# Expert rows read back as halves by the sync engine, stores by it too, and another order at the head borders

**Trace summary.** The page is one execution under the profiler, slowest core; times in us unless marked ns, Lnnn a source line. Parts: engine busy times, 40 slices in busy tenths (PEclk is TensorE's granted clock), DMA queues, the critical chain, the costliest instruction groups (busy, mean ns, idle before and its releaser), DMA issues.

```text
span 2451.0 us, 32787 instructions
## 1 busy us (share of the span) xinstructions
PE 2271.6 (93%) x11976; PEld 1899.8 (78%) x11976; DVE 1617.1 (66%) x1407; ACT 1269.2 (52%) x1265; POOL 517.4 (21%) x428
## 2 busy tenths in 40 slices
PE   7899999969999999995999899999979999999991
PEld 4678788858888888884999788888858887887870
DVE  4341423388888888886622554565688888888885
ACT  5522222357777777774422211211457877777862
POOL 1100000012323333331100221223013323322311
PEclk9999999989999999997999999999989999999995
DMA  3411110149999999997422312121179999999985
GB/s 118 152 34 52 45 34 13 36 162 338 369 370 374 372 378 371 381 381 280 124 104 86 110 57 72 62 88 39 64 272 382 373 381 366 366 364 359 371 304 209
DMA packets 135999, 540.08 MB, mean 220 GB/s; under 512 B 29456, under 2 KB 62224, under 8 KB 85248
## 3 DMA queue, kind: packets, MB, share of 16 engines
q1 hardware_dynamic: 101792, 449.11, 49.7%
q0 software_dynamic: 34144, 90.11, 10.2%
HBM read 516.06 MB, written 56.62 MB: 234 GB/s over the span
## 4 chain that ended last, share of the span: by engine, by line
PE 62%; DMA 12%; DVE 9%; ACT 5%; issue 5%; POOL 0%; DVEq 0%; ACTq 0%; SPq 0%; POOLq 0%
PE ps_pj L468 13%; PE ps_pj L470 13%; PE ps_pj L469 13%; DMA raw<-in_moe_w_dram 10%; PE ps_tr L468 6%; PE ps_tr L470 6%; PE ps_tr L469 6%; DVE w_lo L442 4%; ACT w_hi L436 4%; PE ps_tr L1748 1%; PE ps_aux L1383 1%; PE ps_aux L1106 1%; PE ps_tr L1113 1%; PE ps_aux L1769 1%; DVE x_sb L2060 1%
## 5 line engine op out<-in xcount | busy, mean ns | idle before, releaser
L442 DVE TENSOR_TENSOR w_lo<-raw,w_hi 128x2048 fp32r<-128x2048 f32 x424 | 972.1, 2298 | 272.6 <-ACT w_hi L436 268.2
L436 ACT ACTIVATE w_hi<-raw 128x2048 fp32r<-128x2048 f32 x424 | 811.9, 1915 | 350.4 <-DMA raw<-in_moe_w_dram 172.1
L468 PE MATMUL ps_pj<-w_hi,xt_hi 128*128 128x512 f32 x1024 | 411.3, 402 | 5.0 <-DVE xt_lo L1795 4.7
L470 PE MATMUL ps_pj<-w_hi,xt_lo 128*128 128x512 f32 x1024 | 405.9, 396 | 0.0
L469 PE MATMUL ps_pj<-w_lo,xt_hi 128*128 128x512 f32 x1024 | 404.9, 395 | 0.0
L468 PE MATMUL ps_pj<-w_hi,ht_hi 128*128 128x256 f32 x1024 | 294.8, 288 | 2.6 <-ACT v_out L1408 2.6
L469 PE MATMUL ps_pj<-w_lo,ht_hi 128*128 128x256 f32 x1024 | 289.6, 283 | 0.0
L470 PE MATMUL ps_pj<-w_hi,ht_lo 128*128 128x256 f32 x1024 | 289.6, 283 | 0.0
L468 PEld LDWEIGHTS ps_pj<-w_hi,xt_hi 128*128 128x128 f32 x1024 | 194.7, 190 | 48.9 <-DVE xt_lo L1795 5.5
L470 PEld LDWEIGHTS ps_pj<-w_hi,xt_lo 128*128 128x128 f32 x1024 | 193.4, 189 | 45.4
L469 PEld LDWEIGHTS ps_pj<-w_lo,xt_hi 128*128 128x128 f32 x1024 | 194.1, 190 | 42.8
(11 more groups left out here) (270 smaller groups left out, 3270.6 us busy)
## 6 DMA issues: line engine op xcount, KB each, us to landing
raw<-in_moe_w_dram SPq DMA_DIRECT2D x384, 1024.0 KB
raw<-in_sgu_w_in_dram SPq DMA_DIRECT2D x16, 1024.0 KB
raw<-in_gla_w_in_dram SPq DMA_DIRECT2D x8, 1024.0 KB
h_rows<-raw POOLq DMA_DIRECT2D x16, 512.0 KB, 2.9
half<-y_rows POOLq DMA_DIRECT2D x16, 512.0 KB, 4.4
v_rows<-v_out POOLq DMA_DIRECT2D x8, 1024.0 KB, 4.6
raw<-in_sgu_w_out_dram SPq DMA_DIRECT2D x8, 1024.0 KB
v_s<-v_rows POOLq DMA_DIRECT2D x8, 1024.0 KB, 5.6
```

The costliest lines, as they stand in the source:

```text
L436: act.activation(m.w_hi[b % ring][:], m.raw[:, b % RAW, :], ACT.Copy).then_inc(st.hi, 1)
L442: dve.tensor_tensor(m.w_lo[b % ring][:], m.raw[:, b % RAW, :], m.w_hi[b % ring][:].bitcast(F32), ALU.subtract).then_inc(st.split, 1)
L468: pe.matmul(out, hi_l, hi_r, start=first, stop=False)
L470: return pe.matmul(out, lo_l, hi_r, start=False, stop=last)
```

**Timings so far.**

| | before |
|---|---|
| median of 3 runs | 2458.37 us (2456.33 to 2458.55) |
| the profiled execution, its own time | 2452.66 us |
| its span | 2451.0 us |
| granted clock of PE, mean | 0.967 |
| PE busy | 2271.6 us (93%) |
| PE weight loads busy | 1899.8 us (78%) |
| DVE busy | 1617.1 us (66%) |
| ACT busy | 1269.2 us (52%) |
| POOL busy | 517.4 us (21%) |
| chain that ended last, by engine | PE 62%, DMA 12%, DVE 9%, ACT 5%, issue 5% |

**Reference program.**

```python
for i in range(DEPTH):
    j = i // N_MIXERS
    if i % N_MIXERS == 0:
        x = x + gla_mixer(rmsnorm(x, gla_norm[j]), ...)
    else:
        x = x + sgu_mixer(rmsnorm(x, sgu_norm[j]), ...)
    x = x + hier_moe(rmsnorm(x, moe_norm[i]), ...)     # top 2 of 32 experts: y = sum of gate * expert row
return rmsnorm(x, final_norm)

# gla_mixer, per head, chunks of 64:
S_c = diag(exp(B_c)) S_{c-1} + sum_{s in c} (k_s * exp(B_c - b_s)) v_s^T
o_t = q_t S_c
o = rmsnorm(o, head_g) * silu(r);  x += o @ w_out
```

**Modification.** The rows are loaded by SP in both places, as halves (a ring of 3 in the entry, of 6 in the tail), started by a semaphore that POOL raises after the last scatter. SP does it in the entry after three value slices and before the fourth. In the entry the two adds of the next tile stand on both sides of the scaling of this one. The output has 8 slots and is stored by SP. POOL issues the decay load of head 0 ahead of the router's constants, and the decay load ahead of the gain load in every head. In the gate stage, logarithms of tiles 4 to 7 come after the first value tile. In the heads the root and reciprocal are taken for 7 tiles, then for the last; the turn of the first output tile (in the last head, pair) stands in the middle of the last projection, and the last gate's product comes later.

```diff
-    with sp.Fori(0, SLICES // RAW) as i:
-        for k in range(RAW):
-            slot_free(i * RAW + SGU_V_AT + k)
-            sp.dma_start(m.raw[:, k, :].rearrange("p (c n) -> p c n", c=DC),
-                         s_in[:, :, bass.ds(i * (RAW * SLICE) + HALF + k * SLICE, SLICE)]).then_inc(s.w.full[k], LANDED)
+    for k in range(SLICES):
+        if k == 3:
+            sum_loads(sp, m, s, d, 0, HALF_RING, m.half)
+        slot_free(SGU_V_AT + k)
+        sp.dma_start(m.raw[:, k % RAW, :].rearrange("p (c n) -> p c n", c=DC),
+                     s_in[:, :, HALF + k * SLICE:HALF + (k + 1) * SLICE]).then_inc(s.w.full[k % RAW], LANDED)
...
     sp_experts(sp, m, s, d, 1)
+    sum_loads(sp, m, s, d, 1, HALVES_IN, m.halves_in)
+    for t in range(TILES):
+        sp.wait_ge(s.fin, t + 1)
+        sp.dma_start(d.out[0, t * P:(t + 1) * P, :], m.o_out[:, t, :]).then_inc(s.out[t % 4], 16)
...
-def project(pe, s, n, out, stationary, moving):
+def project(pe, s, n, out, stationary, moving, between=None):
...
     for c in range(DC):
+        if c == DC // 2 and between is not None:
+            between()
...
-    for t in range(4, TILES):
-        gate_log(act, m, s, t)
     for t in range(TILES):
         take_v(act, m, s, 0, t)
-        if t < 2:
-            for u in range(2):
-                decay_hi(act, m, s, 4 + 2 * t + u)
         if t in (0, 1, 3, 4):
             u = (0, 2, None, 4, 6)[t]
             decay_exp(act, m, s, u)
             decay_exp(act, m, s, u + 1)
+        if t == 0:
+            for u in range(4, TILES):
+                gate_log(act, m, s, u)
+        if t == 1:
+            for u in range(4, TILES):
+                decay_hi(act, m, s, u)
...
-def heads_pool(pool, m, s, d):
+def heads_pool(pool, m, s, d, first):
     def load(h):
+        pool.dma_start(m.dec[:], d.dec[:, bass.ds(h * DK, DK)].rearrange("(t p) k -> p t k", p=P)).then_inc(s.head_in, 16)
         pool.dma_start(m.head_g[:], d.gla_head_g[0][bass.ds(h, 1), :].partition_broadcast(P)
                        .rearrange("q o n -> q (o n)")).then_inc(s.head_in, 16)
-        pool.dma_start(m.dec[:], d.dec[:, bass.ds(h * DK, DK)].rearrange("(t p) k -> p t k", p=P)).then_inc(s.head_in, 16)
...
+        rows(12 + TILES - 1, TILES - 1, 0, lambda: turn_pair(0) if last_head else turn(0))
         wait_split(pe, s.w, h * 4 + GLA_AT + 3)
         ot = [m.ot_hi, m.ot_lo]
-        if last_head:
-            turn_pair(0)
-        else:
-            turn(0)
...
+        def root(a, b):
+            act.wait_ge(s.o_evac, h * TILES + b + 2)
+            act.activation(m.ostd[:, a:b], m.oss[:, a:b], ACT.Sqrt, scale=1.0 / DV, bias=m.eps[:, 0:1]).then_inc(s.o_std, 1)
...
-        act.wait_ge(s.o_evac, h * TILES + TILES + 2)
-        act.activation(m.ostd[:], m.oss[:], ACT.Sqrt, scale=1.0 / DV, bias=m.eps[:, 0:1]).then_inc(s.o_std, 1)
+            if t == TILES - 2:
+                root(0, TILES - 1)
...
+        if last:
+            pair_hi(0)
+        else:
+            turned_hi(0)
+        root(TILES - 1, TILES)
         gate(TILES - 1)
...
+        def inverse(k, a, b):
+            dve.wait_ge(s.o_std, h * 2 + k + 1)
+            dve.reciprocal(m.orstd[:, a:b], m.ostd[:, a:b]).then_inc(s.head_step, 1)
+            dve.wait_ge(s.head_step, h * 3 + k + 2)
+
+        def last_gate():
+            gate_gain(TILES - 1)
+            inverse(1, TILES - 1, TILES)
+            dve.wait_ge(s.rgh, h * TILES + TILES)
...
+def sum_loads(sp, m, s, d, layer, ring, slots):
+
+    sp.wait_ge(s.rows_out, layer + 1)
     for j in range(TILES * TOP):
         t, k = j // TOP, j % TOP
-        if j >= HALF_RING:
-            pool.wait_ge(s.sum, j - HALF_RING + 1)
+        if j >= ring:
+            sp.wait_ge(s.sum, layer * TILES * TOP + j - ring + 1)
         rows = d.y[k * SEQ + t * P:k * SEQ + (t + 1) * P, :]
-        pool.dma_start(m.half[:, j % HALF_RING, :], rows).then_inc(s.pair_in[j % HALF_RING], 16)
-    pool.wait_ge(s.h, 3 * TILES)
...
+        sp.dma_start(slots[:, j % ring, :], rows).then_inc(s.pair_in[j % ring], 16)
...
+def sum_half(dve, m, s, layer, j, ring, slots):
+
+    t, k = j // TOP, j % TOP
+    slot = j % ring
+    earlier = len(range(slot, TILES * TOP, HALF_RING)) if layer == 1 and slot < HALF_RING else 0
+    dve.wait_ge(s.pair_in[slot], 16 * (earlier + j // ring + 1))
+    if k > 0:
+        dve.wait_ge(s.sum, layer * TILES * TOP + j)
+    dve.scalar_tensor_tensor(m.x[:, t, :], slots[:, slot, :], m.gate[:, k, t:t + 1], m.x[:, t, :],
+                             ALU.mult, ALU.add).then_inc(s.sum, 1)
...
     for k in range(2):
         split_lo(dve, m, s.w, SGU_V_AT + k, SGU_V_AT + k)
-    entry_sum(dve, m, s, 0)
-    for t in range(TILES + 1):
+    add(0)
+    add(1)
+    for t in range(TILES):
         if t + 1 < TILES:
-            entry_sum(dve, m, s, t + 1)
-        if t < TILES:
-            if t >= 2:
-                dve.wait_ge(s.n_tr, 2 * TILES + t + 1)
-            tile_scale(dve, m, s, 2, t, m.h2[:, t % 2, :], s.h, step)
+            add(2 * t + 2)
+        if t >= 2:
+            dve.wait_ge(s.n_tr, 2 * TILES + t + 1)
+        tile_scale(dve, m, s, 2, t, m.h2[:, t % 2, :], s.h, step)
         if t >= 1:
-            u = t - 1
-            dve.wait_ge(s.n_hi, 2 * TILES + u + 1)
-            cols = slice(u * P, (u + 1) * P)
-            dve.tensor_tensor(m.ht_lo[:, :, cols], m.tr[u % 2][:].rearrange("p (c n) -> p c n", c=DC),
-                              m.ht_hi[:, :, cols].bitcast(F32), ALU.subtract).then_inc(s.n_lo, 1)
+            low(t - 1)
+        if t + 1 < TILES:
+            add(2 * t + 3)
+    low(TILES - 1)
...
     gates_pool(pool, m, s, d)
+    heads_pool(pool, m, s, d, 0)
...
     moe_pool(pool, m, s, d, 0, d.sgu_norm[0])
-    entry_pool(pool, m, s, d)
+    pool.sem_inc(s.rows_out, 1)
+    pool.wait_ge(s.h, 3 * TILES)
```

More of the change, by code:

```diff
@@ L22 @@
 X_LOADS = 4
-PAIRS = 6
+HALVES_IN = 6
 HALF_RING = 3
@@ L329, in memory @@
     at[0] = region
-    m.pair = put("pair", [P, PAIRS, TOP, D])
-    m.o_out = put("o_out", [P, 4, D])
-    assert at[0] <= after_norm
+    m.halves_in = put("halves_in", [P, HALVES_IN, D])
+    m.o_out = put("o_out", [P, TILES, D])
+    assert at[0] <= top - 256 - 32
     m.tr = [ctx.enter_context(nc.psum_tensor(f"ps_tr{k}", [P, 2 * BANK], F32)) for k in range(2)]
@@ L405, in semaphores @@
     s.masked = sem("route_one_hot")
-    s.pair_in = [sem(f"pair_in{k}") for k in range(PAIRS)]
+    s.pair_in = [sem(f"pair_in{k}") for k in range(HALVES_IN)]
+    s.rows_out = sem("rows_out")
     s.v_act = sem("v_slice_activated")
@@ L1033, in gates_dve @@
     split_lo(dve, m, s.w, 2, 2)
-def heads_pool(pool, m, s, d):
+def heads_pool(pool, m, s, d, first):
     def load(h):
+        pool.dma_start(m.dec[:], d.dec[:, bass.ds(h * DK, DK)].rearrange("(t p) k -> p t k", p=P)).then_inc(s.head_in, 16)
         pool.dma_start(m.head_g[:], d.gla_head_g[0][bass.ds(h, 1), :].partition_broadcast(P)
                        .rearrange("q o n -> q (o n)")).then_inc(s.head_in, 16)
-        pool.dma_start(m.dec[:], d.dec[:, bass.ds(h * DK, DK)].rearrange("(t p) k -> p t k", p=P)).then_inc(s.head_in, 16)
-    for k in range(2):
-        pool.wait_ge(s.dec_out[k], 16 * TILES // 2)
-    load(0)
+    if first == 0:
+        for k in range(2):
+            pool.wait_ge(s.dec_out[k], 16 * TILES // 2)
+        load(0)
+        return
     with pool.Fori(1, HEADS) as h:
@@ L1047, in heads_pool, with project_rows @@
         load(h)
-def project_rows(pe, m, s, h, n, t, slot):
+def project_rows(pe, m, s, h, n, t, slot, between=None):
     w, ht = [m.w_hi, m.w_lo], [m.ht_hi, m.ht_lo]
@@ L1054, in project_rows @@
             lambda c, part: ht[part][:, c, t * P:(t + 1) * P],
-            lambda c, part: w[part][slot][:, c * SLICE:(c + 1) * SLICE])
+            lambda c, part: w[part][slot][:, c * SLICE:(c + 1) * SLICE], between)
 def project_qk(pe, m, s, h, g):
@@ L1086, in head, with rows @@
         first = h * HEAD_GROUPS
-        def rows(n, t, slot):
-            project_rows(pe, m, s, h, n, t, slot)
+        def rows(n, t, slot, between=None):
+            project_rows(pe, m, s, h, n, t, slot, between)
         if not first_head:
@@ L1115, in head @@
                           start=True, stop=True).then_inc(s.o_mm, 1)
-        rows(12 + TILES - 1, TILES - 1, 0)
         def turn(t):
@@ L1199, in head, with pair_hi, turned_hi @@
             act.activation(m.tr[t % 2][:, BANK:BANK + DV], m.tr[t % 2][:, 0:DV], ACT.Square, accum_out=m.oss[:, t:t + 1]).then_inc(s.o_evac, 1)
-        act.wait_ge(s.o_evac, h * TILES + TILES + 2)
-        act.activation(m.ostd[:], m.oss[:], ACT.Sqrt, scale=1.0 / DV, bias=m.eps[:, 0:1]).then_inc(s.o_std, 1)
+            if t == TILES - 2:
+                root(0, TILES - 1)
+        def pair_hi(t):
+            act.wait_ge(s.ot_tr, h * TILES + t + 2)
+            act.activation(m.ot_hi[:, t:t + 2, :], m.ps[0].rearrange("p (t v) -> p t v", t=2),
+                           ACT.Copy).then_inc(s.ot_hi, 2)
```

(58 more changed lines are left out.)

**Estimate beforehand.** The prediction took TensorE's waits at four places as time that comes off the end: 3 + 1 + 3.5 + 5 + 3 = 15.5 us, plus 1 us of clock, about 16.5, so 2442 us, range 2434 to 2450.

**Effect.** New time over old: 0.9869, so faster.

| | before | after |
|---|---|---|
| median of the runs | 2457.35 us (2447.25 to 2458.55, 4 runs) | 2421.01 us (2419.21 to 2427.79, 4 runs) |
| ratio, 95% interval | | 0.9869 (0.9847 to 0.9892) |
| the profiled execution, its own time | 2452.66 us | 2419.21 us |
| its span | 2451.0 us | 2417.5 us |
| mean granted clock | 0.967 | 0.971 |

The kernel became 1.3% faster: 36.3 us by the medians, 33.5 us by the two traced spans. The page of the kernel after begins with its span, then busy time, share and instructions of the engines.

The account below looks back on a forecast made before the run.

Parts of the forecast that it names:

- The head exits: Heads: TensorE waits 4.2 us in five places for the first gated rows; split root and earlier first turn save 3.5 us.
- 1 us for the clock: Whole kernel: shorter idle stretches cost TensorE less clock, 1 us on top of the 15.5 us sum.
- The end: After the last store's issue at 2440.30, 10 us of the span follow; SP may save 1 us.
- The entry: Between last scatter and first scaled tile: scaling before the fourth half, weight slices not sharing DMA engines; 5 us.
- Gates and first decay load: Head 0: decay load issued 2.5 to 3 us earlier, 3 us; other order of logarithms may save 1 us waiting for ACT.
- The other order of logarithms: Gate stage before head 0: may take away 1 us of waiting for ACT.
- The start of the tail: Tail: a half should land in about 3.5 us, the 1 MB pair took 5.33; then VectorE sets the pace; 2 us.
- The fear that SP would hold back the fourth value slice: Entry and gating unit: slice behind sixteen row loads, later weight slices late; lose some 15 us, about 2463 us; slower 0.03.

**Why the prediction was right in its direction and wrong in its size.**

**What decided the outcome.** The kernel gained 36.3 us by the medians (2457.35 to 2421.01), 20 more than the 15.5 to 16.5 forecast. The traces give 12.9 us to the head exits, 7.9 to the end of the program, 7.2 to the entry, 6.2 to the gates and the first decay load, 1.9 to the start of the tail. Against the forecast that is 8.4 us more at the exits (12.9 against 4.5 with the clock), 6.9 at the end, 2.2 each at the entry and the gates. The gates and the start of the tail rest on the two traces alone; nothing there was put back. The exits are the main cause: with only the old exits put back the kernel took 2433.63 us, 12.6 of the 36.3 lost again, and the stretch that holds them went from 353.5 us to 367.8.

**The head exits were forecast at 3.5 us, with 1 us for the clock; they brought 12.9.** This step failed. The forecast took one line of TensorE's waits, 4.2 us for the gated rows (a head's output, normed and gated) between 80 and 430 us, and stopped there. But the heads end at 515 us and not at 430. Missing were:
- waits. From the last state product of a head to its first output product TensorE stood for 6.6 us over the four heads before, and for 0.2 after. Beside the 4.2 us these are 1.6 us in the last head, under another line (for the low part of the first output rows), and 0.8 us that the trace puts down to no releaser;
- 2.0 us that are no wait. The same way took 23.5 us over the four heads before and 15.1 after, 8.4 less, of which the waits explain 6.4. Of these 2.0 us some 0.8 came back with only the first turn put behind the last projection;
- the clock. Waits of 1.5 us (2.2 in the last head) were followed by 3.41 us at half clock behind three of four exits in the kernel before, 1.6 us each, 4.8 together. With the old exits put back it fell behind all four, with only the first turn put back behind none. The mean granted clock of 0.98 to 0.99 in windows of some 80 us between 180 and 430 us hid it; a window of 4 us behind an exit shows 0.61.

These add up to 13.2 us, and 0.3 went the other way elsewhere in the stretch.

The Trainium skill ("TensorE: Matmul & The Clock Gate", "HAM oscillation — how this bites in real kernels") tells of such a kernel, whose clock fell again after every wait for data, so that the fall was paid once per round. There the waits were for DMA, and longer than these. By that rule, waits that repeat cost more than their own length; the trace agrees, with 4.8 us of clock on 6.6 us of waits.

**The mechanism of the exits was right, but not whole.** The root of seven tiles runs ahead of the last one, its table load of 1.28 us included, and no wait for gated rows is left after the change. Yet in the first three heads some 1.2 of the 1.5 us before were a wait for the second gated row. VectorE took it behind the last gate's product, which waited for a second table load of ScalarE. The change moves that product too, and the forecast had no term for it. The split root and this move together are worth about 8.6 us, and the turn inside the projection 4.3: with only the turn put back, 0.7 us a head of waiting returned and 1.5 in the last. For the table load the Trainium skill ("ScalarE: Activation LUTs", "What ACT_TABLE_LOAD costs") has 1283 ns, and the trace agrees with 1.28 us; of the drain of about 1.38 us that the page adds, this trace shows nothing, as the load starts 0.02 us after the instruction ahead of it has ended and the root 0.01 us after the load.

**The end was forecast at 1 us and brought 7.9.** This step failed too. The forecast saw that 10 us of the span follow the issue of the last store, gave no account of what fills them, and let SP save 1 us. They were 3 us of landing and 7.3 us of GpSimd's closing drain (from 2443.43 us to the end at 2451.0), which starts once its own program is through. With only the eight stores of the old kernel given to SP, and GpSimd's wait for their landing gone with them, the end shrank from 12.3 us to 4.4 and the kernel took 0.9951 of its time (0.9934 to 0.9969). With only the stores given back to GpSimd in the new kernel, a drain of 7.26 us stood behind the last store again, and the end took 9.1 us.

**The entry was forecast at 5 us and brought 7.2.** The mechanism was right, the term was too small. The first scaled tile was forecast 5 us earlier; counted from the last scatter, it and the first turn, which follows it, came 6.0 us earlier (the turn after 14.1 us instead of 20.1): 3.2 us because the first half lands sooner (3.56 us instead of 6.31 in the chain) and 2.8 us from the first addition to that turn. The further 1.2 us came by the last value store. With only the old order of additions put back in the new kernel the entry lost 2.1 us; the other 5.1 came with the loads by SP ahead of the weight slices, which were tried only together.

**Gates and first decay load were forecast at 4 us (3 and 1) and brought 6.2.** The other order of logarithms is worth 2.3 us (first projection to last decay store: 55.8 us in the two traces with the old order, 53.5 in the six with the new one), the load follows the last store by 3.3 us instead of 6.3, as forecast, and its landing and the rest up to the first state update take 0.8 us less.

**The start of the tail was forecast at 2 us and brought 1.9.** The additions and scalings then took 31.6 us, before 31.5: VectorE sets the pace, as forecast.

**The fear that SP would hold back the fourth value slice and lose 15 us** came true in its first half only. The slice went out 40.4 us after the last scatter, before 13.3 us ahead of it, but TensorE waited for no weight slice in the entry. After the entry nothing is given back: the stretch from the last value store to the experts takes 440.1 us, before 439.9.

**What to carry to other kernels.**

Price a wait of TensorE by the windows behind it too: look at the granted clock of the 4 us after each repeated wait, and at all lines of the same border, up to the last round of the loop. Look at what each engine does after its last useful instruction: an engine whose closing drain is long should not issue the last transfer, and should not wait for it either. An activation that needs another table can be done for all tiles but the last, ahead of the last one, if the engine is free there, as ScalarE was here. Then look for the next table load as well, and for what another engine holds back while it waits for it.

**What the runs showed of the hardware that was not expected.**

- GpSimd closes with a drain that took 6.04 us in the five traces where its last transfer was a scatter that had landed, 7.26 and 7.34 us behind output stores, and 20.08 us where it began with a pair load of 1 MB in flight. ScalarE's took 0.3 us and VectorE's 1.3, each beside the engine's last instruction. Why GpSimd's is long stays open.
- The same exit, with waits of 1.5 us (2.2 in the last head), set off a stretch at half clock in ten of twelve cases (3 of 4, 3 of 4 and 4 of 4 exits in the three traces with the old exits); with only the first turn put back, and waits of 0.7 us in three heads and 1.5 in the last, in none of four; with waits of at most 0.2 us, in none of sixteen. So a wait of 1.5 us did not always do it. Why it did not in three cases (head 0 of two traces, the last head of this one) stays open.
- The two expert stages, whose code is the same in all eight traces, differ by up to 7.8 and 12.5 us between executions. A change of 5 us can't be confirmed from a few whole times here, but can be seen in the stretch that it touches: cut at the same instructions, the four traces with the new exits agree to 0.4 us in the stretch that holds them.
